# A chunked RWKV-7 stage on one core: operands read in place, chunk pairs interleaved in a written-out order, matmuls in place of PE transposes

**Profiler page.** One profiled execution on the slowest core, in us unless ns is written; L12 is line 12 of the kernel. 1 busy time (PEld: TensorE's weight loads), 2 busy tenths in 40 slices (PEclk: granted clock), 3 DMA queues, 4 the chain that ended last, 5 costly groups with the idle time before them and its releaser, 6 DMA issues. The chain is left out here.

```text
span 2924.3 us, 45047 instructions
## 1 busy us (share of the span) xinstructions
PE 2267.2 (78%) x17277; PEld 1501.1 (51%) x17277; DVE 956.5 (33%) x1713; ACT 506.7 (17%) x1139; POOL 516.5 (18%) x586
## 2 busy tenths in 40 slices
PE   3999422988894855999685777887889998489994
PEld 2887312777783752333374665554545557433333
DVE  4001786133226231222212224663334512212223
ACT  0002120111111010111000004553323410011110
POOL 0331132121011003333200004330000000133321
PEclk8999655788786867999798788999999999599997
DMA  1874002100000264999123112005455660679972
GB/s 50 266 261 118 4 29 96 61 3 3 3 3 4 58 206 167 383 379 380 76 79 105 50 32 75 1 1 177 132 168 159 205 197 29 207 273 377 379 292 92
DMA packets 240024, 408.03 MB, mean 140 GB/s; under 512 B 56418, under 2 KB 193923, under 8 KB 213820
## 3 DMA queue, kind: packets, MB, share of 16 engines
q1 hardware_dynamic: 193900, 350.05, 33.7%
q0 software_dynamic: 38656, 50.83, 5.4%
q10 hardware_dynamic: 7264, 4.36, 0.5%
HBM read 499.44 MB, written 79.44 MB: 198 GB/s over the span
## 5 line engine op out<-in xcount | busy, mean ns | idle before, releaser
L394 PE MATMUL banks<-slots,work 128*128 128x260 f32 x1920 | 425.3, 384 | 8.8 <-DMA work<-in_rw_wv 2.3
L394 PEld LDWEIGHTS banks<-slots,work 128*128 128x128 f32 x1920 | 366.1, 191 | 67.0 <-issue 10.6
L1523 PE MATMUL banks<-slots,work 128*64 128x512 f32 x1536 | 343.9, 600 | 0.2
L2462 PE MATMUL banks<-slots 128*128 128x508 f32 x512 | 251.7, 606 | 8.7 <-ACT work L2562 7.4
L1523 PEld LDWEIGHTS banks<-slots,work 128*64 128x64 f32 x1536 | 106.8, 138 | 203.5 <-issue 202.3
L1549 PE MATMUL banks<-slots,work 128*64 128x512 f32 x768 | 177.0, 603 | 3.6 <-DVE work L1601 3.6
L2533 DVE COPY slots<-banks 64x256 f32<-64x256 f32 x256 | 109.3, 427 | 190.3 <-PE banks L2367 185.4
L904 PE MATMUL banks<-slots 64*64 64x64 f32 x3200 | 142.4, 246 | 28.6 <-issue 17.7
L904 PEld LDWEIGHTS banks<-slots 64*64 64x64 f32 x3200 | 134.9, 161 | 28.8 <-issue 28.7
L1235 POOL DMA_INDIRECT expert_lists<-work x20 | 19.5, 973 | 707.1 <-DVEq L238 701.6
L904 PE MATMUL banks<-work 64*64 64x64 f32 x3200 | 126.3, 230 | 12.8 <-DVE work L995 9.9
(11 more groups left out here) (394 smaller groups left out, 3136.6 us busy)
## 6 DMA issues: line engine op xcount, KB each, us to landing
slots<-in_moe_wgate SPq DMA_DIRECT2D x64, 1024.0 KB, 14.8
slots<-in_moe_wup SPq DMA_DIRECT2D x64, 1024.0 KB, 17.1
slots<-in_moe_wdown SPq DMA_DIRECT2D x64, 1024.0 KB, 12.9
sample_cache_rows<-in_cache_kv POOLq DMA_DIRECT2D x128, 256.0 KB
slots<-in_cache_kv SPq DMA_DIRECT2D x256, 128.0 KB, 2.2
slots<-sample_cache_rows SPq DMA_DIRECT2D x32, 512.0 KB, 6.0
slots<-sample_cache_rows SPq DMA_DIRECT2D x64, 256.0 KB, 5.9
slots<-expert_result_rows SPq DMA_DIRECT2D x8, 1024.0 KB, 7.2
```

The lines of the kernel that those rows point to most:

```text
L394: last = nc.tensor.matmul(c.pair[u][0:out_rows, s, :], ring[u][:, k, :], x[:, k, HALF * s:HALF * s + HALF], start=(k == 0), stop=(k == kt ...
L1523: last = mm(c.bank[v][SEAT * j:SEAT * j + SEAT, :], xt[v][:, k, SEAT * j:SEAT * j + SEAT], weights.gate_up_of[2 * s + j][:, k], start=(k = ...
L2462: last = mm(HIDDEN[:, 0:KVH * NCMP_S], s.w1[:, u // NB, j, :], s.xt[u % 2][:, :, j % 8, first:first + NCMP_S], start=(j == 0), stop=(j == 15))
```

**Starting point.**

| what | us |
|---|---|
| median of 3 runs | 2939.31 (2929.65 to 2939.59) |
| the profiled execution's own time | 2925.95 |
| its span | 2924.3 |
| TensorE busy | 2267.2 (78% of the span) |
| VectorE, ScalarE, GpSimd busy | 956.5, 506.7, 516.5 |
| granted TensorE clock, mean of the span | 0.862 |
| the window 490 to 892 us, in which the stage `rwkv_chunks` lies: TensorE busy | 346.89 of 402 |

**Computes.**

```
def step(S, inp):
    r_t, d_t, k_t, v_t, kk_t, a_t = inp
    sa = jnp.einsum('bhij,bhj->bhi', S, -kk_t)
    S = S * d_t[:, :, None, :] + sa[..., None] * (kk_t * a_t)[:, :, None, :] + v_t[..., None] * k_t[:, :, None, :]
    return S, jnp.einsum('bhij,bhj->bhi', S, r_t)
s_T, o = lax.scan(step, s0.astype(F32), (tm(r), tm(decay), tm(k), tm(v), tm(kk), tm(a)))
```

**Change tried.**

1. The buffers r, k, a, b, v of a chunk and the ten copies a round that filled them (lines 949 and 965) are gone. Matmuls read slots 4 to 8 at the chunk's columns (`block_of`). O is written back over r of its own chunk, as before.
2. All four engines' loops are written out: no `Fori`, no register in a wait, no no-op ahead of a product.
3. The order. The list `inner` has 52 entries. An entry with `/` belongs to the products of pair i, one with `-` to the serial chain of pair i - 1. So the chain of a pair stands between the products of the next pair. The first pair runs with no chain between, and after the last pair its chain stands alone. TT has two buffers, by the parity of the pair. X/RHS and T/U have buffers of their own.
4. Bt, Kt, Vt are matmuls with the identity for both halves: 32 MATMULs as any product of one term.

The number of banks, the split over engines and each evacuation's form are as before.

```
-    names = ["r", "k", "a", "b", "v", "LT", "join", "T", "TT", "X", "MT", "AB", "AK", "Bt", "Kt", "Vt"]
+    names = ["LT", "join", "T", "TT0", "TT1", "X", "MT", "AB", "AK", "Bt", "Kt", "Vt", "RHS", "U"]
...
+    source = {"r": c.slot(4), "k": c.slot(5), "v": c.slot(6), "a": c.slot(7), "b": c.slot(8)}
+    NPAIR = NCH // 2
+
+    def block_of(i, u, name):
+        if name in source:
+            t = (2 * i + u) * CH
+            return source[name][:, :, t:t + CH]
+        if name == "TT":
+            return buf[u][f"TT{i % 2}"]
+        return Z if name == "Z" else buf[u][name]
+
+    inner = ["LT/0", "L/0", "LT/1", "L/1", "RHS-0",
+             "X1/0", "X1/1", "U-0", "T1/0", "TT1/0", "O-0", "T1/1", "TT1/1", "Z-0",
+             "X2/0", "X2/1", "MT/0", "T2/0", "TT2/0", "RHS-1", "T2/1", "TT2/1", "AB/0",
+             "X3/0", "X3/1", "U-1", "T3/0", "TT3/0", "O-1", "T3/1", "TT3/1", "Z-1",
+             "X4/0", "X4/1", "MT/1", "T4/0", "TT4/0", "AK/0", "T4/1", "TT4/1", "AB/1",
+             "X5/0", "X5/1", "AK/1", "Bt/0", "TT5/0", "TT5/1", "Bt/1", "Kt/0", "Kt/1", "Vt/0", "Vt/1"]
+    order = []
+    for i in range(NPAIR + 1):
+        for entry in inner:
+            name, u = entry[:-2], int(entry[-1])
+            if entry[-2] == "-" and i >= 1:
+                order.append((i - 1, u, name))
+            if entry[-2] == "/" and i < NPAIR:
+                order.append((i, u, name))
...
             def product(i, u, name, terms, needs=()):
-                b = place[u, name][0]
                 in_sbuf(pe, i, u, needs, before=name)
-                pe.nop(nofuse=True)
-                out = bank(u, name)
+                out = bank(i, u, name)
                 for k in range(KT):
                     for q in range(2):
                         half = slice(HD * q, HD * q + HD)
-                        for x, (lhsT, rhs) in enumerate(terms):
-                            if rhs is None and q == 0:
-                                last = nc.tensor.transpose(out[half, k, :], lhsT[half, k, :], const("ident64")[half, :])
-                                continue
-                            right = const("ident64")[half, :] if rhs is None else rhs[half, k, :]
-                            last = nc.tensor.matmul(out[half, k, :], lhsT[half, k, :], right,
+                        for x, (left, right) in enumerate(terms):
+                            moving = const("ident64") if right == "ident" else block_of(i, u, right)[:, k, :]
+                            last = nc.tensor.matmul(out[half, k, :], block_of(i, u, left)[half, k, :], moving[half, :],
                                                     start=(x == 0), stop=(x == len(terms) - 1))
-            with pe.Fori(0, NCH // 2) as i:
...
+            pe.wait_ge(table_in, 16)
+            for i, u, name in order:
...
         def _(act):
-            with act.Fori(0, NCH // 2) as i:
-                for u in range(2):
-                    act.wait_ge(state_ready, i * 2 + (u + 1))
-                    for n in ("a", "v"):
-                        nc.scalar.copy(buf[u][n], src[n][:, :, ds(i * 2 * CH + u * CH, CH)]).then_inc(chunk_ready[u], 1)
...
-            with pool.Fori(0, NCH // 2) as i:
-                for u in range(2):
-                    pool.wait_ge(state_ready, i * 2 + (u + 1))
-                    for n in ("b", "r", "k"):
-                        nc.gpsimd.tensor_copy(buf[u][n],
-                                              src[n][:, :, ds(i * 2 * CH + u * CH, CH)]).then_inc(chunk_ready[u], 1)
+            for i in range(NPAIR):
                 for lvl in range(1, 6):
```

More of the change, by code:

```diff
@@ L831, in rwkv_chunks @@
[L831 to L840, removed]
@@ L841, in rwkv_chunks @@
-    place, per_round = {}, [0] * 8
-    for u in range(2):
-        for x, n in enumerate([n for v, n in order if v == u]):
+    Z = c.z_state[:, :].rearrange("p (k i) -> p k i", i=HD)
+    source = {"r": c.slot(4), "k": c.slot(5), "v": c.slot(6), "a": c.slot(7), "b": c.slot(8)}
[7 more added lines that the diff above has]
+        return Z if name == "Z" else buf[u][name]
@@ L844, in rwkv_chunks @@
+    inner = ["LT/0", "L/0", "LT/1", "L/1", "RHS-0",
[5 rows of a table added]
+    order = []
[6 more added lines that the diff above has]
+                order.append((i, u, name))
+    place, uses = {}, [0] * 8
+    for u in range(2):
+        for x, (i, _, name) in enumerate([o for o in order if o[1] == u]):
             b = 4 * u + x % 4
-            place[u, n] = (b, per_round[b])
@@ L846, in rwkv_chunks @@
-            per_round[b] += 1
+            place[i, u, name] = (b, uses[b])
+            uses[b] += 1
     with c.stage("rwkv_chunks") as st:
         table_in, window_moved = st.sem("masks_loaded"), st.sem("window_moved")
-        chunk_ready = [st.sem(f"chunk_ready{u}") for u in range(2)]
         joins = [st.sem(f"join_ready{u}") for u in range(2)]
-        state_ready = st.sem("state_ready", 1)
+        state_ready = st.sem("state_ready")
         full = [st.sem(f"product_in_bank{b}") for b in range(8)]
-        taken = [st.sem(f"product_taken{b}", 1) for b in range(8)]
+        taken = [st.sem(f"product_taken{b}") for b in range(8)]
@@ L855, in rwkv_chunks @@
         block = st.block()
         def produced(eng, i, u, name):
-            b, n = place[u, name]
-            eng.wait_ge(full[b], i * per_round[b] + (n + 1))
+            b, n = place[i, u, name]
+            eng.wait_ge(full[b], n + 1)
         def in_sbuf(eng, i, u, names, before=None):
@@ L865, in in_sbuf, with bank @@
             for name in names:
-                b, n = place[u, name]
+                b, n = place[i, u, name]
                 least[b] = max(least.get(b, 0), n + 1)
             if before:
-                b, n = place[u, before]
+                b, n = place[i, u, before]
                 least[b] = max(least.get(b, 0), n)
             for b, n in least.items():
-                eng.wait_ge(taken[b], i * per_round[b] + (n + 1))
-        def bank(u, name):
-            return c.bank[place[u, name][0]][:, :].rearrange("p (k t) -> p k t", t=CH)
+                if n:
+                    eng.wait_ge(taken[b], n)
+        def bank(i, u, name):
+            return c.bank[place[i, u, name][0]][:, :].rearrange("p (k t) -> p k t", t=CH)
         @block.sync
@@ L886, in _ @@
         def _(pe):
-            pe.wait_ge(table_in, 16)
             def product(i, u, name, terms, needs=()):
-                b = place[u, name][0]
                 in_sbuf(pe, i, u, needs, before=name)
-                pe.nop(nofuse=True)
-                out = bank(u, name)
+                out = bank(i, u, name)
                 for k in range(KT):
@@ L906, in product @@
-                return last.then_inc(full[b], 1)
-            with pe.Fori(0, NCH // 2) as i:
-                for u in range(2):
[L910 to L937, removed]
@@ L939, in take @@
         def take(eng, i, u, name, op):
             produced(eng, i, u, name)
-            op(bank(u, name)).then_inc(taken[place[u, name][0]], 1)
+            op(bank(i, u, name)).then_inc(taken[place[i, u, name][0]], 1)
         @block.scalar
         def _(act):
-            with act.Fori(0, NCH // 2) as i:
-                for u in range(2):
-                    act.wait_ge(state_ready, i * 2 + (u + 1))
-                    for n in ("a", "v"):
-                        nc.scalar.copy(buf[u][n], src[n][:, :, ds(i * 2 * CH + u * CH, CH)]).then_inc(chunk_ready[u], 1)
[L950 to L956, removed]
+            for i, u, name in order:
+                stem = name.rstrip("12345")
+                if stem in ("X", "Bt", "Kt", "Vt", "RHS", "U"):
+                    take(act, i, u, name, lambda p: nc.scalar.copy(block_of(i, u, stem), p))
+                if stem == "O":
+                    take(act, i, u, name, lambda p: nc.scalar.copy(block_of(i, u, "r"), p))
@@ L980, in _ @@
             tt = nc.vector.tensor_tensor
[L981 to L997, removed]
-                        take(dve, i, u, name, lambda p: tt(w[name], p, wide(mask), ALU.mult))
-                    if stem in ("T", "TT"):
-                        take(dve, i, u, name, lambda p: tt(w[stem], w[stem], p, ALU.add))
-                    if name == "Z":
-                        take(dve, i, u, name, lambda p: tt(Z, Z, p, ALU.add))
-                        dve.drain()
-                        end = ends[:, :, ds(i * 2 + u, 1)].to_broadcast([P, KT, HD])
-                        tt(Z, Z, end, ALU.mult).then_inc(state_ready, 1)
@@ new lines, in _ @@
+            for i, u, name in order:
+                stem = name.rstrip("12345")
+                if name == "LT":
+                    produced(dve, i, u, name)
+                    nc.vector.tensor_copy(buf[u]["LT"], bank(i, u, name))
+                    tt(block_of(i, u, "TT"), bank(i, u, name), wide(const("join0")), ALU.mult)
+                    dve.drain()
+                    tt(block_of(i, u, "TT"), block_of(i, u, "TT"), wide(const("ident64")), ALU.add).then_inc(
```

(17 more changed lines are left out.)

34 lines of the change are left out of this document (31 added, 3 removed).

**Effect.** The edit saved 4.7% of the run time.

The changed kernel takes **2796.71 us** (median of 4 runs, 2793.32 to 2799.37), the kernel before 2939.18 (4 runs beside it, 2929.65 to 2939.59). The ratio is 0.9529, 95% interval 0.9502 to 0.9557. The forecast was 2790, in a range of 2769 to 2842, and it lies 7 us low.

A forecast was written before the change was run, and what follows sets the result against it. TensorE was taken as the bound. 240 units of 0.93 us (224) plus 5.3, 11.7, 4.6, 4.8 and 1.6 gave a 252 us stage, 144 less; 2925.95 - 144 = 2782, plus 8 is 2790 us, range 2769 to 2842.

The forecast's parts named there:

- refills under the window copy: Instruction refills in round 1 while the window copy runs: 4.6 us of TensorE issue waits, kept in the sum.
- rival C: Written-out stream starves TensorE at each 16 KB refill: 3071 us if dear (chance 0.03), 2883 at mild price (0.03).
- The transposes: Bt, Kt, Vt as matmuls: 24 products save 85 us, plain products behind them at 1.2 GHz another 24.
- 4 x 26.8 = 107: Present cost in us of the 24 transposing products: round 1's 26.8 us for six, taken for all four rounds.
- Rival B: Matmuls with the identity in Bt, Kt, Vt cost 3.4 us each, as transposing products do: 2850 us, chance 0.04.
- The loops: Writing out the loops removes three loop heads of about 4.4 us idle and 2 us slow: saves 19 us.
- TensorE idles 4.47 us for nothing but issue: At the head of round 2, TensorE's wait was put down to instruction issue alone, all recovered without loops.
- The order: Chain between the next pair's products: 4.8 us of waits a round covered in rounds 2 to 4, saves 14 us.
- Copies: Three GpSimd copies ahead of the first product go: it starts at 493.3 and not 495.10, saves 1.8 us.
- rival A: TensorE's clock in the stage stays at 0.82 to 0.83 for a reason other than transposes: 2836 us, chance 0.09.
- D: The chain's waits stay uncovered in rounds 2 to 4: 2804 to 2818 us; chance 0.81 together with the forecast.
- Offset of the runs: Timed runs lie 4 to 14 us above the profiled one, so 8 us were added to 2782.

The follow-up runs named there:

- The grouped run: The changed kernel with PE transposes for the first half of Bt, Kt, Vt, all 8 ahead of a product's 16 MATMULs; stage 273.8 us against 258.6.

**Why the prediction was right, point by point.**

**The bound and the level: right.** TensorE bounded the stage. The sum from the bottom gave 252 us, and it is 258.6. Its terms, read off the timeline: the first pair to X1/1 takes 10.1 us (forecast 10.0); from there to the next X1/1 46 units take 54.3 us, where 43 of work and 2.5 of wait leave **8.8 for the refills under the window copy, forecast 4.6**; the next two pairs take 61.0 and 59.5, forecast 59.9; and the last part 73.7, for which 69 units, 1.3 of slow products and 6.4 of chain and end give 72.1. So the step that was mis-sized is "Refills under the window copy", 4.2 of the 6.6 us.

The waits themselves grew only from 4.6 to 5.8 us, within the 4.3 to 7.3 of the other kernels. What the term left out is what a gap costs beyond its idle time: 0.2 us of drain at each, small delays at three refills that no wait is listed for (0.7 together), and 3.4 us at 1.2 GHz behind the gap that ends at 514.13. With rival C I had the mechanism, and I tied its price to the wrong thing: the number of refills, and not the DMA load that meets them.

**The transposes: right in kind, too high by 13 to 30%.** Forecast 85 us for the products and 24 behind them, 109 in all. Measured 96.3 on the written-out kernel, 84.1 on the one with loops, 89.7 taken back from the changed one. One term was too high: "4 x 26.8 = 107" takes round 1 for all four. By their starts the 24 transposing products of the kernel before take 99.3 us, 26.8 in round 1 and 23.5 to 24.9 in each of the others, so 77 us and not 85 could be saved there. The products now stand 0.93 us apart, and the clock is 0.98. Rival B (2850) is out.

The Trainium skill (TensorE: Matmul & The Clock Gate, Terms) says that the transpose mode is 4x faster for FP32. In the forecast I set it against 3.4 us. The grouped run is the fair test, and it shows 2.1x: a transpose takes 0.056 us in a row of its kind, and a matmul with the identity in its place is two MATMULs of 0.058 in a row, 0.117. With the halves in turn that matmul takes 0.058 (0.93 / 16), so what the transpose mode gives alone the overlap gives as well.

**The loops: 19 forecast, 9.8 measured.** The step that failed is "TensorE idles 4.47 us for nothing but issue". GpSimd's copies ran under that idle time, and came out when it went. That is 4.3 of the missing 9.2 us. The rest is in the costlier refills under the window copy and in smaller waits, and was not taken apart. In the changed kernel the copies are gone too, so in the sum this part was repaid.

**The order: 14 forecast, 28 measured.** The waits were sized right (4.8 a pair; 4.4 measured). Left out were the wait for X1 of chunk 0, which RHS-0 now covers, 0.2 us of drain at each gap, and the clock behind the gaps (0.95 without the interleaving). The count from the bottom had RHS-0 in it, so the total did not suffer; only the split among the parts did.

**Copies: 1.8 forecast, borne out, but not by the 1.9 measured.** The forecast's 1.8 us is the wait for GpSimd's three copies ahead of the first product, outside the stage as counted here. Without the copies TensorE's idle time there is 4.62 us where it was 6.50 (old order, matmuls, written out), and 4.57 in the changed kernel where it was 6.80. The changed kernel's first product starts at 495.28 all the same and not at 493.3, since the stage before it ended 2.4 us later in this execution. The 1.9 us inside the stage are another matter: three waits of 1.43 us for copies go, and three of 1.74 ahead of X1 of chunk 0 come, among others. That they equal the forecast is chance.

**The clock, rival A (2836): wrong.** Of three waits of about 2 us at the heads of pairs only the last, at 680.24, was followed by a spell at 1.2 GHz, of 3.4 us. The only other one inside the stage, once its first 5 us are over, is the one behind the refill gap at 514.13; from 517 to 681 us the clock is 1.00.

**D, the chain uncovered: wrong.** No wait for ScalarE or for Z before the last chain.

**Offset of the runs.** I added 8 us to the profiled sum. Behind the stage, where the code is the same, the twelve kernels' executions take 2029 to 2046 us, before 2034.6 and after 2043.8. This is why the spans differ by 126.6 us where the stage fell by 136.0. Whether it is scatter is open: the five kernels in the old order take 2031.6 to 2035.9 us there, six of the seven in the new order 2041.3 to 2046.4, and the seventh, with the added copies, 2029.1. I found no single later stage that holds the difference, and have no cause to name. The medians of the runs fell by 142.5. The profiled execution of before lies at the low end of its runs and that of after at the top of its own, so the profiled time was forecast as 2782 and came out at 2799.4; that the medians missed by 7 us only is in part luck.

**What to carry to other kernels.**

Count a stage from its unit of work and its gaps, not only by subtraction: the parts of this change are worth 9.8, 96.3, 1.9 and 28.0 us in one order of doing them, and the 96.3 is 84.1 or 89.7 in another, while the sum from the bottom was 3% off. Where two kinds of instruction alternate on TensorE, time the pair in its alternation and in groups before calling one of them dear. Each gap on TensorE costs its idle time, 0.2 us of drain and sometimes a spell at half the clock, so filling a 2 us gap returned 3 us a pair here.

**What the runs showed of the hardware that I had not expected.**

- One transpose between each two matmuls: 3.4 us for 8 and 16 instructions; grouped: 1.64 us. That is about 0.13 us for each change of kind.
- The two halves of the array overlap in full only if their matmuls come in turn: 0.93 us against 1.56 for the same 32 MATMULs.
- With large copies on the DMA engines, TensorE's instruction stream runs dry for mostly 2 to 4.6 us at a time, 37.8 us in one stage. With them idle, 5980 MATMULs ran through 175 us without a gap, and in another run refills cost 0.11 to 0.38 us now and then.
- VectorE's addition of the identity, SBUF to SBUF, took 1.22 us beside GpSimd's mask product, and 0.69 without. Operations that read a bank took 0.69 either way.
